# The stage between the output projection and the experts: 1/rms applied per token at evacuation, a 128-column router stationary, and part of the routing work issued inside the projection

**Profile.** The page is one execution under the profiler, slowest core; times in us unless marked ns, Lnnn a source line. Parts: engine busy times, 40 slices in busy tenths (PEclk is TensorE's granted clock), DMA queues, the critical chain, the costliest instruction groups (busy, mean ns, idle before and its releaser), DMA issues.

```text
span 1741.0 us, 20428 instructions
## 1 busy us (share of the span) xinstructions
PE 1629.3 (94%) x8458; PEld 1366.7 (79%) x8459; DVE 1280.0 (74%) x1207; ACT 936.7 (54%) x817; POOL 98.7 (6%) x123
## 2 busy tenths in 40 slices
PE   5979878999988988899999999999999999999995
PEld 2469778999977767788888888888888888888884
DVE  7967345565355435688988988998988988898884
ACT  2022034333335423576776777776676776776772
POOL 2660010200010000000000000000000000000000
PEclk8986689999999558899999999999999999999997
DMA  1000055955545002499998999998999998999990
GB/s 64 13 12 1 7 218 182 237 214 175 180 159 199 21 1 97 172 359 366 350 366 309 348 363 365 351 357 316 347 360 366 347 362 315 346 361 362 353 353 27
DMA packets 61651, 422.26 MB, mean 243 GB/s; under 512 B 8142, under 2 KB 8294, under 8 KB 11505
## 3 DMA queue, kind: packets, MB, share of 16 engines
q1 hardware_dynamic: 58496, 411.03, 62.2%
q0 software_dynamic: 3056, 9.85, 2.9%
HBM read 413.97 MB, written 6.88 MB: 242 GB/s over the span
## 4 chain that ended last, share of the span: by engine, by line
PE 91%; DVE 5%; ACT 2%; issue 1%; DMA 1%; SPq 0%; DVEq 0%; ACTq 0%
PE ps L1388 24%; PE ps L1389 24%; PE ps L1390 23%; PE ps L1295 3%; PE ps L1366 2%; PE ps L1367 2%; PE ps L1576 1%; PE ps L1598 1%; PE ps L1277 1%; PE ps L1380 1%; DVE WL L973 1%; PE ps L1316 1%; PE ps L1341 1%; PE ps L1471 1%; PE ps L1498 1%
## 5 line engine op out<-in xcount | busy, mean ns | idle before, releaser
L973 DVE TENSOR_TENSOR WL<-raw,WH 128x2048 fp32r<-128x2048 f32 x387 | 885.3, 2291 | 214.5 <-ACT WH L516 206.1
L516 ACT CAST WH<-raw 128x2048 fp32r<-128x2048 f32 x387 | 738.7, 1910 | 206.2 <-PE ps L1390 202.2
L1388 PE MATMUL ps<-WH,XEH 128*128 128x512 f32 x896 | 360.4, 402 | 2.4 <-issue 2.4
L1389 PE MATMUL ps<-WL,XEH 128*128 128x512 f32 x896 | 354.9, 396 | 0.0
L1390 PE MATMUL ps<-WH,XEL 128*128 128x512 f32 x896 | 354.4, 395 | 0.0
L1390 PEld LDWEIGHTS ps<-WH,XEL 128*128 128x128 f32 x896 | 168.2, 188 | 42.8
L1388 PEld LDWEIGHTS ps<-WH,XEH 128*128 128x128 f32 x896 | 169.1, 189 | 40.7 <-issue 2.6
L1389 PEld LDWEIGHTS ps<-WL,XEH 128*128 128x128 f32 x896 | 169.0, 189 | 36.6
L1388 PE MATMUL ps<-WH,AFH 128*128 128x512 f32 x448 | 179.1, 400 | 1.6 <-DVE WL L973 1.6
L1390 PE MATMUL ps<-WH,AFL 128*128 128x512 f32 x448 | 177.6, 396 | 0.0
L1389 PE MATMUL ps<-WL,AFH 128*128 128x512 f32 x448 | 177.5, 396 | 0.0
(11 more groups left out here) (356 smaller groups left out, 1944.4 us busy)
## 6 DMA issues: line engine op xcount, KB each, us to landing
raw<-in_we SPq DMA_DIRECT2D x336, 1024.0 KB, 5.1
raw<-in_wd SPq DMA_DIRECT2D x51, 1024.0 KB, 4.9
bias_rows<-SC POOLq DMA_DIRECT2D x1, 3072.0 KB, 36.2
BIAS<-bias_rows POOLq DMA_DIRECT2D x16, 128.0 KB, 9.0
X<-in_xT SPq DMA_DIRECT2D x1, 1056.0 KB, 5.0
out_yT<-XN SPq DMA_DIRECT2D x2, 528.0 KB, 2.7
out_ks<-KCT POOLq DMA_DIRECT2D x1, 1024.0 KB, 8.0
out_vs<-VC POOLq DMA_DIRECT2D x1, 1024.0 KB, 9.9
```

Source lines behind the costliest of these rows:

```text
L516: a.copy(WH[tile[2] % SPLIT][:, :], raw[slot_][:, :]).then_inc(sem("hi_made"), 1)
L973: v.tensor_tensor(WL[tile[2] % SPLIT][:, :], raw[tile[2] % RING][:, :], hi_, ALU.subtract)\
L1388: t_.matmul(out, sh, mh, start=first, stop=False)
L1389: t_.matmul(out, sh, ml, start=False, stop=False)
```

**Timings so far.**

| what | before |
|---|---|
| time, median of 3 runs | 1742.06 us (1739.66 to 1744.48) |
| profiled execution, its own time | 1742.76 us |
| its span | 1741.0 us |
| TensorE matmul busy | 1629.3 us (94%) |
| VectorE busy | 1280.0 us (74%) |
| ScalarE busy | 936.7 us (54%) |
| last projection matmul starts | 672.66 us |
| first expert matmul starts | 708.66 us |
| reciprocal of the rms, 128 x 264, VectorE | 1.80 us |
| HTL, six pieces of 128 x 512, VectorE | 3.66 us |
| HTH, one piece of 128 x 512, ScalarE | 0.59 us |
| XEH, one copy of 128 x 2048, ScalarE | 1.87 us |
| XEL, one copy of 128 x 2048, VectorE | 2.29 us |
| table load ahead of the gates' Exp, ScalarE | 1.28 us |
| one dispatch step, 128 x 128, VectorE (six in 1.25 us) | 0.21 us |

**Computes.**

```python
def rmsnorm(x, g):
    y = xf * lax.rsqrt(jnp.mean(xf * xf, axis=-1, keepdims=True) + EPS)
    return (y * g.astype(jnp.float32)).astype(x.dtype)

def moe_swiglu(h, w_router, w_gu, w_down):
    logits = jnp.einsum('btd,de->bte', h, w_router, preferred_element_type=jnp.float32)
    top_v, top_i = lax.top_k(logits, TOP_K)
    gates = jax.nn.softmax(top_v, axis=-1)
    comb = jnp.einsum('btk,btke->bte', gates, jax.nn.one_hot(top_i, N_EXPERTS, dtype=jnp.float32))
    out = jnp.zeros(h.shape, jnp.float32)
    for e in range(N_EXPERTS):
        out = out + comb[..., e:e + 1] * swiglu(h, w_gu[e], w_down[e]).astype(jnp.float32)
    return out.astype(h.dtype)

# layer 1, after attention
x = x + o @ w_o[j]
h = rmsnorm(x, g_ffn[l])
x = x + moe_swiglu(h, w_router[l // 2], w_exp_gate_up[l // 2], w_exp_down[l // 2])
```

**Patch.** The weights of the router are placed in columns 0 to 7 of a 128-column stationary `WRP`, one for each feature chunk, with a ninth stationary whose column 8 is ones. `route_part` sums squares and logits of all 264 tokens into one bank, six of eight chunks inside the projection. `XN` now holds x times the gain, without 1/rms. Logits and sum are copied out and turned to token-major together; the root and the reciprocal are then 128 x 3, and 1/rms is the per-partition scale of the copies `HTH` and `HTL`. Part of the token transposes stand ahead of the logits. The third token block is columns 136 to 263 with a mask `lim`, in place of 8 rows. The gates are worked out after the first dispatch, and the low half of the first gather is evacuated in four pieces by two engines. The copies of expert tile 2 (`hi`, `lo`) come later in the order.

```diff
-HT_BANK = (0, 1, 2, 5, 6, 7)
-GATHER0, GATHER = (0, 4), (0, 0)
+HT_BANK = (4, 5, 2, 3, 0, 1)
+HT_DONE = (1, 3, 2, 4, 5, 6)
+LOGIT_BANK, TURN_BANK, POS_BANK = 7, 6, 7
+GATHER0, GATHER = (4, 0), (0, 0)
+PIECE = (0, P, NT - P)
...
-        WR = sb("WR", [P, KC, E])
...
-        AFH, AFL = sb("AFH", [P, DFE // P, P], F32R), sb("AFL", [P, DFE // P, P], F32R)
+        AFH = sb("AFH", [P, DFE // P, P], F32R)
+        WRP, AFL = in_one_place(ctx, [("WRP", [P, KC + 1, P])], [("AFL", [P, DFE // P, P], F32R)])
+        LT = SIL[:, 0, 0:NT]
...
+            pool.wait_ge(sem("s_read"), NH + 1)
+            g.memset(WRP[:, :, :], 0.0).then_inc(sem("router_cleared"), 1)
+            pool.wait_ge(sem("router_cleared"), 1)
+            g.memset(WRP[:, KC, E:E + 1], 1.0).then_inc(sem("sum_column"), 1)
+            pool.dma_start(WRP[:, 0:KC, 0:E], wr).then_inc(sem("router_loaded"), 16)
...
             for n in range(O0, NDENSE):
                 for c in range(2 * (n - O0), 2 * (n - O0) + 2):
                     square(3, c, sem("resid_o"), c + 1)
-                if n == NDENSE - 1:
-                    norm_root(3)
-                hi(dense(n + SPLIT))
+                if n < NDENSE - 1:
+                    hi(dense(n + SPLIT))
+
+            act.wait_ge(sem("logits_made"), 1)
+            a.copy(LT, ps[:, LOGIT_BANK, 0:NT]).then_inc(sem("logits_in_sbuf"), 1)
+            act.wait_ge(sem("logits_turned"), 1)
+            a.activation(root3[:, :], ps[:, TURN_BANK, 0:3 * P].rearrange("p (t x) -> p t x", t=3)[:, :, E], ACT.Sqrt,
+                         bias=epsb[:, :], scale=1.0 / D).then_inc(sem("root_ready"), 1)
             act.wait_ge(sem("kv_stored"), 64)
-
+            act.wait_ge(sem("rstd_ready"), 4)
             for t in range(3):
-                rows = tokens(t)
                 for hf in range(2):
-                    act.wait_ge(sem("h_turned"), 2 * t + hf + 1)
-                    if t == 2 and hf == 0:
-                        act.wait_ge(sem("padded"), 4)
-
-                        act.wait_ge(sem("gap_ready"), 1)
-                        a.activation(r4[:, :, :], r3[:, :, :], ACT.Exp).then_inc(sem("gexp_ready"), 1)
-                    a.copy(HTH[0:rows, t, hf * 512:hf * 512 + 512], ps[0:rows, HT_BANK[2 * t + hf], :]).then_inc(sem("hth_ready"), 1)
+                    act.wait_ge(sem("h_turned"), HT_DONE[2 * t + hf])
+                    a.activation(HTH[:, t, hf * 512:hf * 512 + 512], ps[:, HT_BANK[2 * t + hf], :], ACT.Copy,
+                                 scale=rstd3[:, t:t + 1]).then_inc(sem("hth_ready"), 1)
+            hi(dense(NDENSE - 1 + SPLIT))
...
             tokens_hi(1, GATHER0[0])
+            for b in (1, 3):
+                act.wait_ge(sem("first_gathered"), b + 1)
+                a.copy(XEL[:, 2 * b:2 * b + 2, :].rearrange("p c n -> p (c n)"), ps[:, GATHER0[1] + b, :])\
+                    .then_inc(sem("first_lo_act"), 1)
+            act.wait_ge(sem("gap_ready"), 1)
+            a.activation(r4[:, :, :], r3[:, :, :], ACT.Exp).then_inc(sem("gexp_ready"), 1)
+            table_ahead(ACT.Silu)
...
+                for i in range(2):
+                    c = 2 * (n - O0) + i
+                    dve.wait_ge(sem("resid_o"), c + 1)
+                    v.tensor_scalar(XN[:, c, :], X[:, c, :], vec[:, G_FFN1, c:c + 1], None, ALU.mult)\
+                        .then_inc(sem("xn_ready"), 1)
                 if n < NDENSE - 1:
                     lo(dense(n + SPLIT))
-            norm(3, G_FFN1, sem("xn_ready"))
-            lo(dense(NDENSE - 1 + SPLIT))
-
-
-            dve.wait_ge(sem("kv_stored"), 64)
-            dve.wait_ge(sem("logits_made"), 1)
-            dve.wait_ge(sem("route_consts"), 5)
-            link(v.tensor_copy(LG[:, 0:2, :], ps[:, 3, 0:2 * E].rearrange("p (t e) -> p t e", t=2)))
-            link(v.tensor_copy(LG[0:TS, 2, :], ps[0:TS, 3, 2 * E:3 * E]))
+
+            v.memset(SELM[:, 3, :], 1.0).then_inc(sem("sel_ready"), 1)
+            dve.wait_ge(sem("route_consts"), 6)
+            dve.wait_ge(sem("root_ready"), 4)
+            v.reciprocal(rstd3[:, :], root3[:, :]).then_inc(sem("rstd_ready"), 1)
+            dve.wait_ge(sem("rstd_ready"), 4)
+            link(v.tensor_tensor(LG[:, :, :], ps[:, TURN_BANK, 0:3 * P].rearrange("p (t x) -> p t x", t=3)[:, :, 0:E],
+                                 rstd3[:, :].unsqueeze(2).to_broadcast([P, 3, E]), ALU.mult))
             for t in range(3):
-                link(v.max(top[:, t, :], LG[:, t, :]))
+                v.max(top[:, t, :], LG[:, t, :]).then_inc(sem("top_ready"), 1)
+            dve.wait_ge(sem("top_ready"), 3)
...
+            v.tensor_tensor(r2[:, :, :], LG[:, :, :], second, ALU.is_equal).then_inc(sem("ties_ready"), 1)
+            v.tensor_tensor(over[:, :], top[:, :, 0], top[:, :, 1], ALU.is_gt).then_inc(sem("over_ready"), 1)
+            v.tensor_tensor(r1[:, :, :], LG[:, :, :], second, ALU.is_gt).then_inc(sem("above_ready"), 1)
             flat = lambda x: x[:, :, :].rearrange("p t e -> p (t e)")
+            dve.wait_ge(sem("ties_ready"), 1)
             link(v.tensor_tensor_scan(flat(r3), flat(dz), flat(r2), 0.0, ALU.mult, ALU.add))
-            link(v.tensor_reduce(v1[:, :], r1[:, :, :], AX_X, ALU.add))
-            link(v.tensor_tensor(r3[:, :, :], r3[:, :, :], v1[:, :].unsqueeze(2).to_broadcast([P, 3, E]), ALU.add))
-            link(v.tensor_scalar(r3[:, :, :], r3[:, :, :], 2.0, None, ALU.is_le))
+            dve.wait_ge(sem("over_ready"), 1)
+            link(v.tensor_tensor(r3[:, :, :], r3[:, :, :], over[:, :].unsqueeze(2).to_broadcast([P, 3, E]), ALU.add))
+            link(v.tensor_tensor(r3[:, :, :], r3[:, :, :], lim[:, :, :], ALU.is_le))
             link(v.tensor_tensor(r2[:, :, :], r2[:, :, :], r3[:, :, :], ALU.mult))
-            v.tensor_tensor(SELM[:, :, :], r1[:, :, :], r2[:, :, :], ALU.add).then_inc(sem("sel_ready"), 1)
-            dve.wait_ge(sem("sel_ready"), 1)
-            v.tensor_tensor(r3[:, :, :], LG[:, :, :], first, ALU.subtract).then_inc(sem("gap_ready"), 1)
-            dve.wait_ge(sem("gexp_ready"), 1)
-            link(v.tensor_tensor(GATE[:, :, :], r4[:, :, :], SELM[:, :, :], ALU.mult))
-            link(v.tensor_reduce(v1[:, :], GATE[:, :, :], AX_X, ALU.add))
-            link(v.reciprocal(v1[:, :], v1[:, :]))
-            link(v.tensor_tensor(GATE[:, :, :], GATE[:, :, :], v1[:, :].unsqueeze(2).to_broadcast([P, 3, E]), ALU.mult))
-
+            dve.wait_ge(sem("above_ready"), 1)
+            v.tensor_tensor(SELM[:, 0:3, :], r1[:, :, :], r2[:, :, :], ALU.add).then_inc(sem("sel_ready"), 1)
+
+            def hidden_tokens_lo(t, hf):
+                half_ = slice(hf * 512, hf * 512 + 512)
+                dve.wait_ge(sem("hth_ready"), 2 * t + hf + 1)
+                v.scalar_tensor_tensor(out=HTL[:, t, half_], in0=ps[:, HT_BANK[2 * t + hf], :],
+                                       scalar=rstd3[:, t:t + 1], in1=HTH[:, t, half_].bitcast(F32),
+                                       op0=ALU.mult, op1=ALU.subtract).then_inc(sem("ht_ready"), 1)
+
+            dve.wait_ge(sem("kv_stored"), 64)
+            hidden_tokens_lo(0, 0)
+            hidden_tokens_lo(0, 1)
             dve.wait_ge(sem("pos_made"), 1)
-            link(v.memset(POS[:, :, :], 0.0))
-            link(v.tensor_copy(POS[:, 0:2, :], ps[:, 4, 0:2 * E].rearrange("p (t e) -> p t e", t=2)))
-            link(v.tensor_copy(POS[0:TS, 2, :], ps[0:TS, 4, 2 * E:3 * E]))
-            link(v.scalar_tensor_tensor(out=POS[:, :, :], in0=POS[:, :, :], scalar=1.0, in1=SELM[:, :, :],
-                                        op0=ALU.add, op1=ALU.mult))
-            link(v.tensor_scalar(POS[:, :, :], POS[:, :, :], -1.0, None, ALU.add))
-
-            need = cnt[:, :].rearrange("p (e k) -> p e k", k=2)
-            total = ps[0:1, 4, 3 * E:4 * E]
-            link(v.tensor_scalar(need[:, :, 0], total, float(P) + 0.5, None, ALU.is_gt))
-            link(v.tensor_scalar(need[:, :, 1], total, 2.0 * P + 0.5, None, ALU.is_gt))
-
+            dve.wait_ge(sem("sel_ready"), 2)
+            link(v.scalar_tensor_tensor(out=POS[:, :, :], in0=ps[:, POS_BANK, 0:4 * E].rearrange("p (t e) -> p t e", t=4),
+                                        scalar=1.0, in1=SELM[:, :, :], op0=ALU.add, op1=ALU.mult))
 
...
-            dve.wait_ge(sem("padded"), 4)
             dispatch(zero, 0, value(dve, zero + 1))
+            for t in (1, 2):
+                for hf in range(2):
+                    hidden_tokens_lo(t, hf)
+            v.tensor_tensor(r3[:, :, :], LG[:, :, :], first, ALU.subtract).then_inc(sem("gap_ready"), 1)
+            lo(dense(NDENSE - 1 + SPLIT))
+            for b in (0, 2):
+                dve.wait_ge(sem("first_gathered"), b + 1)
+                v.tensor_copy(XEL[:, 2 * b:2 * b + 2, :].rearrange("p c n -> p (c n)"), ps[:, GATHER0[1] + b, :])\
+                    .then_inc(sem("first_lo_dve"), 1)
+
+            dve.wait_ge(sem("gexp_ready"), 1)
+            link(v.tensor_tensor(GATE[:, :, :], r4[:, :, :], SELM[:, 0:3, :], ALU.mult))
```

(136 more changed lines are left out.)

2 lines of the change are left out of this document (removed).

**Predicted.** Projection and experts were taken as bound by TensorE, with engines waiting in turn between. That stretch ending 17 us earlier, against 2.7 us added in the projection, was netted as 14.5 us: 1727.5 us, range 1721 to 1735.

**After the run.** Run time went down by 1.0%.

The changed kernel took 1724.34 us (median of 4 runs, 1724.23 to 1725.35), beside 1742.13 us for the kernel before (4 runs, 1739.66 to 1744.48). The ratio is 0.9899 with a 95% interval of 0.9882 to 0.9916, so it is faster by 17.8 us. The two profiled executions have spans of 1741.0 and 1722.6 us, 18.4 us apart, and can be split by three events that both traces have.

What follows compares the result with a forecast made beforehand.

Steps and rivals of the forecast that it cites:

- The stretch: Last projection matmul to first expert matmul, 35.7 us at a clock of 0.71, was to end 17 us earlier.
- The first product: First expert product, after the last piece of XEL and handovers, placed at about 691.5 us.
- Logits ready: After the last projection matmul at 672.66 us: route parts end at about 675.3, logits turned at 677.
- Positions: Between selection and dispatch: selection placed at 680.3 us, positions at 681.6, dispatch at 683.
- from the scaled logits to the selection: Step ahead of the positions: scale placed at 677.6 us, selection at 680.3.
- the 0.9 us allowed behind the gathers: Last piece of XEL and handovers, from the gathers' end at 690.6 us to the first expert product at about 691.5.
- The gathers: Two gathers after the dispatch, ahead of the experts: keep their earlier 7.58 us, to 690.6 us.
- Six router matmuls inside the projection: Six added matmuls of 264 columns at 0.45 us each, costing 2.7 us on a full TensorE.
- The experts: Expert products give nothing back: ring full before they begin, and TensorE, not the weights' transfer, sets their pace.
- The router's 8.55 us: The router's 24 matmuls between projection and experts, 8.55 us, counted as removed from the path.
- The way to a slower kernel: Late work ahead of the gather, clock low through gathers and first products, router weights late: 1750 us; slower, chance 0.02.

**Why the prediction was right.**

The prediction was 1727.5 us in a range of 1721 to 1735; 1724.3 us was measured. The direction and the main mechanism were right. Several terms were mis-sized, and that the time came out within 3.2 us of the forecast is in part luck: the stretch gave 1.6 us less than was forecast, while 4.2 us in the experts, which had no term, and about 0.9 us of clock at the start of the projection came on top.

The main cause of the gain is that the stretch between the last projection matmul and the first expert product, in which TensorE, VectorE and ScalarE wait for each other, shrank from 36.00 to 20.46 us, 15.5 of the 18.4 us between the two profiled spans. TensorE is busy nearly all the time on both sides of it (before, for 25.90 of 25.90 us in the projection and for 1005.86 of 1011.40 us in the experts), so nothing hid the saving. Three parts carry it, each sized by putting it back alone in the changed kernel. With the norm of all 264 columns made first and the router behind it, out of the projection, the kernel took 1728.75 us, 4.4 more. With the gates and the low half of the tokens (HTL) back ahead of the gather, and the low half of the gathered tokens (XEL) copied whole, it took 1732.22 us, 7.9 more (6.0 in the profiled spans). With the router's 8-column matmuls back, inside the projection, it took 1731.72 us, 7.4 more, of which 5.5 us lie in the projection and the stretch behind it. From the traces these are 4.5, 6.5 and 5.5 us for the stretches that each part touches, 16.5 together, beside 16.2 us to explain once the 2.2 us of the experts' down products are set aside. With the projection taken at one and the same clock in its first microseconds (an estimate) they are 3.6, 7.0 and 4.5, 15.1 together, beside 15.6. The same instructions gave middle stretches 1.3 us apart in two traces, so that the sums agree shows no more than that no large part is missing; it does not prove that the parts are independent. TensorE's clock alone does not account for the gain: with 14 filler matmuls in TensorE's waits, which kept the clock up through the high half of the gather, the kernel before took 1738.32 beside 1742.55 us, 4.2 us less, where the change gave 17.8.

Point by point:

- The stretch was to become 17 us shorter. It became 15.5 us shorter (its length before is 36.00 us between the two starts; 35.7 is that of the window that was read). The first product was placed 18.8 us after the last projection matmul and came 20.5 us after it. Logits ready was mis-sized: 4.3 us were allowed, 6.2 were measured, because the route parts of four chunks, not two, and twelve transposes stand there (0.45 us for each matmul, 1.31 for the transposes). Positions were mis-sized too: their twelve 8-column records took 2.35 us, at a granted clock of 0.58, and from selection to positions passed 2.9 us where 1.3 were allowed. Two terms came out shorter and took back half of that: 1.9 us from the scaled logits to the selection, where 2.7 were allowed, and the 0.9 us allowed behind the gathers, where the first product now starts before the last gather matmul ends.
- The gathers were to keep their 7.6 us. They took 7.4, again with the high half slow (4.51 us) and the low half fast (3.04 us).
- Six router matmuls inside the projection were to cost 2.7 us. Only four are ahead of the last projection matmul, 1.8 us at 0.45 each, and the projection became only 0.90 us longer, because full clock came 4.1 us after its start and not 6.1, which these matmuls had no part in. The cost was counted too large there and too small behind it.
- The experts were to give nothing back. They did not, but they gained 4.2 us, and the sum had no term for it. 1.9 us are in the first expert: its first twelve products took 4.4 us before, after 2.4 us of waiting and at a mean clock of 0.61, and 2.8 us now at full clock. 2.2 us are the down products of all eight experts, faster by 0.2 to 0.3 us each. That is not the stage at all: 32 bytes of padding ahead of AFH and AFL in the kernel before gave the same 39.82 us for an expert's down products in place of 40.12, and a kernel 2.9 us faster (1738.93 beside 1741.84 us).
- The router's 8.55 us were taken as a fixed cost to be removed. They were in part its form: with that form TensorE's granted clock was 0.51 through the router and 0.50 through the transposes behind it (0.63 and 0.53 in a second trace of the same instructions), and with the 128-column stationary alone, after the same wait, 0.68 and 1.00. By itself this was worth only 2.0 us, since VectorE's gates and HTL still stand between the selection and the gather.
- The way to a slower kernel (the router's weights late, the clock low throughout) did not happen: the projection has no idle time, and the clock was at 1.00 from 674 to 683 us.

The Trainium skill, TensorE: Matmul & The Clock Gate, section "What's actually happening", says of the clock that "the default state is throttled, and activity releases the throttle". The traces agree as far as they go: eight added matmuls of 264 columns in a wait brought the high half of the gather from 4.7 to 3.1 us. What the profile counts as busy and what the clock did were two things there: on 8-column matmuls TensorE was busy for 3.79 of 3.80 us at a mean clock of 0.76, and then for 3.60 of 3.60 at 0.50, its lower level. But the form does not settle it alone: 24 such records inside the full projection were followed once by 9.4 us at 1.00 and once by 3.4 us at 0.50.

What stays open: 3 us of spread between the kernels ahead of the projection, where they have the same code (644.3 to 647.3 us), so medians less than 3 us apart are read here with the traces and not alone. The traces have a spread of their own, 1.3 us in the projection and 1.3 us in the stretch behind it for the same instructions, and why the clock rose or fell sooner in one than in the other was not tried. Why the place in SBUF matters to the down products and hardly to the gate and up products was not tried.

**What to carry to other kernels.**

Between two stretches that keep one engine full, list the chain step by step from the last full instruction to the first, and move off it what the next step does not read: here the gates, two thirds of the low half, the scaling of 264 columns. What a part is worth depends on where it stands: the router's 128-column form gave 2.0 us alone in the old order, and undoing it in the new one, where it also carries the sum of squares and half of it stands in the full projection, cost about 4.5 us in the stretches that it touches. After any change, compare the stretches that it does not touch too: 2.2 of the 18.4 us came from tensors that only moved.

**What the runs showed of the hardware.**

- The granted clock fell during or behind narrow work without a gap, but not each time. Matmuls with a 128-column stationary and 8 moving columns ran at 0.11 us a record at full clock. As the router of the kernel before (three traces, one of them with 2.8 us of filler ahead) they ran at a mean clock of 0.51 to 0.63, and the transposes behind them at 0.50 to 0.54. Inside the full projection one group of 24 records was followed by 9.4 us at 1.00 and the next by 3.4 us at 0.50. Matmuls of 264 columns in the router's place (two traces) ran at 0.68 and were followed by 1.00.
- A wait of 3 us on TensorE ahead of the router is recorded at a clock of 1.00, and the fall comes in the work behind it (0.51 or 0.63 with 8 moving columns, 0.68 with 264).
- With the same instructions and TensorE busy throughout, full clock was granted 3.1 us after the start of the projection in one trace and 6.1 us in another, and the projection took 26.34 and 27.68 us.
- Moving AFH and AFL from 32 bytes above a multiple of 64 to a multiple of 64 took about 2 ns from each of the down products' matmuls (401, 397 and 396 ns to 399, 395 and 395), in all eight experts (40.12 us to 39.82 for those without a gather). The Trainium skill, SBUF — State Buffer, section "Operand start alignment", says that an operand must start at a multiple of its element size, which both places meet; the difference is one of speed alone, and the padded run measures it.
